# Sixteen more expert weight pieces cast to bfloat16 in memory, with shorter packets

**Trace summary.** How to read it: one execution, slowest core, us unless ns; L and a number is a source line. 1 busy time by engine, 2 the same in 40 slices (tenths; PEclk the granted TensorE clock), 3 DMA queues, 4 the chain that set the end, 5 groups by cost and what they waited for, 6 DMA issues and landing times.

```text
span 3366.3 us, 49766 instructions; the slowest of 8 cores (3347.7 to 3366.3 us)
## 1 busy us (share of the span) xinstructions
PE 2596.7 (77%) x17360; PEld 1602.6 (48%) x17360; DVE 1715.1 (51%) x4362; ACT 824.0 (24%) x1449; POOL 415.5 (12%) x647
## 2 busy tenths in 40 slices
PE   3868472788888888788978846378888988889883
PEld 2443131555655555555643323255555655556550
DVE  0658786544444333334555668653443444434558
ACT  3578451111111111110116646011111111111105
POOL 2401001111111111111000000111111111111004
PEclk9989695899999989998999979699999999999995
DMA  9958989999999999999999975699999999999972
GB/s 208 152 72 119 139 166 166 172 186 186 194 188 193 181 174 174 175 177 174 172 156 108 124 114 109 136 179 194 188 189 189 187 195 187 193 186 186 175 139 100
DMA packets 123963, 555.58 MB, mean 165 GB/s; under 512 B 15382, under 2 KB 53588, under 8 KB 72940
## 3 DMA queue, kind: packets, MB, share of 16 engines
q0 software_dynamic: 106176, 500.86, 88.3%
q1 hardware_dynamic: 17548, 51.54, 4.8%
HBM read 974.49 MB, written 61.92 MB: 308 GB/s over the span
## 4 chain that ended last, share of the span: by engine, by line
DMA 40%; PE 36%; DVE 9%; issue 7%; ACT 5%; POOLq 1%; POOL 1%; DVEq 0%; SPq 0%; another core or an unknown queue 0%; ACTq 0%
DMA wslot<-moe_w 37%; PE ps L928 7%; PE ps L979 7%; PE ps L972 6%; PE ps L993 6%; PE ps L1030 1%; PE ps L536 1%; PE ps L939 1%; DVE hit L1475 1%; DMA wslot<-mod_w 1%; DVE xres L1527 1%; PE ps L715 1%; PE ps L793 1%; POOLq L330 1%; DVE xc L1323 1%
## 5 line engine op out<-in xcount | busy, mean ns | idle before, releaser
L979 PE MATMUL ps<-xgT,wslot 128*128 128x256 bf16 x4096 | 583.9, 290 | 262.9 <-DMA wslot<-moe_w 262.8
L1564 DVE TENSOR_TENSOR hid<-silu,ps 128x256 bf16<-128x256 f32 x512 | 215.4, 421 | 949.9 <-ACT silu L1205 941.8
L1205 ACT ACTIVATE silu<-ps 128x256 f32<-128x256 f32 x512 | 196.7, 384 | 1768.6 <-PE ps L979 1768.4
L979 PEld LDWEIGHTS ps<-xgT,wslot 128*128 128x128 bf16 x4096 | 417.6, 103 | 354.8 <-issue 286.2
L972 PE MATMUL ps<-xgT,wslot 128*128 128x256 bf16 x4096 | 575.8, 287 | 11.3 <-DVE hid L1564 5.1
L993 PE MATMUL ps<-wslot,hid 128*128 128x512 bf16 x2048 | 481.1, 379 | 18.6 <-DVE hid L1564 18.6
L1525 DVE SCALAR_TENSOR_TENSOR xres<-xres,ps 128x512 f32<-128x512 f32 x512 | 348.8, 687 | 253.0 <-PE ps L928 252.5
L928 PE MATMUL ps<-yg,selT 128*128 128x512 bf16 x1920 | 458.6, 379 | 18.1 <-DVE xres L1525 10.9
L972 PEld LDWEIGHTS ps<-xgT,wslot 128*128 128x128 bf16 x4096 | 418.9, 103 | 98.3 <-issue 15.2
L293 POOL DMA_DIRECT2D wslot<-moe_w x345 | 186.3, 540 | 1414.4 <-PE ps L993 689.6
L993 PEld LDWEIGHTS ps<-wslot,hid 128*128 128x128 bf16 x2048 | 199.0, 98 | 260.8 <-issue 23.6
(11 more groups left out here) (266 smaller groups left out, 2527.9 us busy)
## 6 DMA issues: line engine op xcount, KB each, us to landing
wslot<-moe_w POOLq DMA_DIRECT2D x345, 1024.0 KB, 37.1
moe_half<-moe_w POOLq DMA_DIRECT2D x39, 1024.0 KB, 19.3
wslot<-moe_half POOLq DMA_DIRECT2D x39, 1024.0 KB, 29.8
wslot<-mod_w POOLq DMA_DIRECT2D x24, 1024.0 KB, 15.5
xst<-x_in SPq DMA_DIRECT2D x4, 2048.0 KB, 13.9
xres<-x_in SPq DMA_DIRECT2D x16, 512.0 KB, 3.9
xm_rows<-xm_tok SPq DMA_DIRECT2D x32, 256.0 KB, 14.2
y<-xres SPq DMA_DIRECT2D x16, 512.0 KB, 2.6
```

Source lines behind the costliest of these rows:

```text
L979: mm = e.matmul(ps[b][:, 256:512], wslot(p3)[:, dc, fc * 128:(fc + 1) * 128], xgT[e_ % 2][:, dc, :], start=dc == 0, stop=dc == KC - 1)
L1205: e.activation(out=s1[fc % 2], in_=ps[4 + fc % 2][:, 0:256], func=AF.Silu).then_inc(msem['silu'], 1)
L1564: e.tensor_tensor(out=hid[fg % 2][:, fc, :], in0=s1[fc % 2], in1=ps[4 + fc % 2][:, 256:512], op=ALU.mult).then_inc(msem['hid'], 1)
```

**Timings so far.**

| what | value |
|---|---|
| time, median of 3 runs | 3370.32 us (3355.88 to 3393.2) |
| span of the profiled execution (slowest core, 5) | 3366.3 us |
| spans of all cores in it | 3347.7 to 3366.3 us |
| TensorE busy | 2596.7 us, 77% |
| VectorE busy | 1715.1 us, 51% |
| GpSimd's DMA queue, time of its packets | 88.3% of 16 engines' span |
| chain that ended last: DMA, TensorE | 40%, 36% |
| of it, loads of float32 expert pieces | 37% |
| issues of float32 pieces into slots | 345 |
| casts in memory, and loads of their results | 39 and 39 |

**Task.**

```python
def expert_choice_moe(x, router_w, w1, w3, w2):
    cap = EC_FACTOR * T // N_EXPERTS
    aff = softmax((x @ router_w).astype(float32), axis=-1)
    gate, idx = top_k(swapaxes(aff, 1, 2), cap)
    xg = vmap(lambda xb, ib: xb[ib])(x, idx)
    hid = silu(einsum('becd,edf->becf', xg, w1)) * einsum('becd,edf->becf', xg, w3)
    yg = einsum('becf,efd->becd', hid, w2) * gate[..., None]
    return scatter_add(idx, yg)
```

**Patch.** There are 24 pieces cast for layer 0 in place of 14, and 31 for layer 1 in place of 25. The list is now filled by kind of piece first: w2's last piece of all experts from 1 on, then w2's second piece, then one of w3. The cast's DMA is given its two sides in another order: 256 runs of 2048 values, that is 8 KB read and 4 KB written each, in place of the contiguous piece. Of the casts for layer 0, nine in place of three are issued unpaced in the attention stage, and two more before GpSimd waits for the reload of `xres`; that wait is now for three of four loads on each semaphore. For layer 1 there is one more in the gating stage, and five more after it.

```diff
-NHALF = (14, 25)
+NHALF = (24, 31)
 
 def halved(l):
-    tags = [(e_, nm, fg) for e_ in range(1, NE) for nm, fg in (('w2', 1), ('w2', 3))]
-    tags += [(e_, 'w3', 2) for e_ in range(1, NE)]
+    tags = [(e_, nm, fg) for nm, fg in (('w2', 3), ('w2', 1), ('w3', 2)) for e_ in range(1, NE)]
     return sorted(tags[:NHALF[l]])
...
+        def short(piece):
+
+            return piece.rearrange("(a b) (c n) -> b c a n", b=16, c=2)
+
         def halve(e, n, paced):
...
-                e.dma_start(out=half_d[k], in_=W[l, e_, fg]).then_inc(half_st[k % 2], 16)
+                e.dma_start(out=short(half_d[k]), in_=short(W[l, e_, fg])).then_inc(half_st[k % 2], 16)
                 nhalf[0] += 1
...
             issue(e, 'modr0_3_1')
-            halve(e, 3, False)
+            halve(e, 9, False)
             meet(e, 'pool')
...
             halve(e, 3, False)
             meet(e, 'pool')
             issue(e, 'modr0_5_1')
+            halve(e, 2, True)
             for i in range(4):
-                e.wait_ge(xres_ld[i], 64)
+                e.wait_ge(xres_ld[i], 48)
             halve(e, NHALF[0] - nhalf[0], True)
             pool_moe(e, gp, 0)
             halve(e, 12, True)
...
             issue(e, 'w_out1_1')
-            halve(e, 9, True)
+            halve(e, 10, True)
             meet(e, 'pool')
             issue(e, 'modr1_5_1')
             halve(e, NHALF[0] + NHALF[1] - nhalf[0], True)
             pool_moe(e, gp, 1)
```

**After the run.** New time over old: 1.0148, so slower.

The changed kernel took 3413.52 us (median of 4 runs, 3405.07 to 3447.47), the kernel before 3374.89 us beside it (4 runs, 3355.88 to 3393.2). The ratio is 1.0148, with a 95% interval of 1.0102 to 1.0195: slower by 1.5%, where I had forecast about 1% faster. The ratios here are worked out over the fast runs on both sides and need not equal the quotient of the two medians beside them (1.0114 here), and the highest of the four runs, 3447.47 us, had one die at a granted clock of 0.84 in place of 0.90.

What follows compares the result with a forecast made beforehand. It took the DMA engines to set the pace in the mixtures. A saving of 46 us there (29 + 17) less 10 us of costs elsewhere gave 36 us, so 3334 us, range 3308 to 3364 us.

Steps and rivals of the forecast that it cites:

- The saving in the mixtures: Both mixtures: each added cast piece saves about 2.9 us of DMA time, 29 us in layer 0, 17 us in layer 1.
- The nine casts "should fit" into idle DMA time: Attention: nine casts of about 10 us take 90 us of a stretch with DMA share 0.72 and should fit.
- The six more casts for layer 1: Ahead of layer 1's mixture: five more casts take 50 us of a stretch with DMA share 0.56 and should fit.
- The cost ahead of layer 0's mixture: Costs set against the saving: 6 us at the reload of xres, 4 us on rows and stages meeting more traffic.
- The term for the reload: Reload of xres, on the chain with 8.88 and 7.53 us: two casts ahead of the wait cost 6 us.
- that for the rows: Rows and stages that meet more traffic: 4 us of added cost.
- Shorter packets as neutral: Casts' DMA in shorter packets: counted as neutral, no term in the sum.
- The way to a slower result: Meetings wait for 55 casts at 14 us, not 10: about 70 us on the chain, 3395 us; slower by over 1%: 0.08.

**Why the time went up.**

**The main cause.** Nine casts of expert weights in place of three were issued without a pace in the attention stage, ahead of the meeting of all five engines that ends it. GpSimd enters the meeting with a drain instruction, which lasted until its last DMA had landed. On core 5 that was 111.8 us in place of 54.5 us, with ScalarE, the last of the others, there at 226 us and the stage over at 280 us. The stage took 116.0 us in place of 64.6 us, mean of the cores. With six of the nine moved a few lines down, behind the meeting, and nothing else changed, the attention took 63.0 us and the kernel fell from a ratio to before of 1.0148 to 0.9984. That is no gain either: in that run the mixtures gave back 40.9 us, and the recurrence and the stretch ahead of layer 0's mixture took 38.1 us more than before.

**The saving in the mixtures** was forecast as 2.9 us a piece: 29 us in layer 0 and 17 us in layer 1. It measured 28.1 us and 11.1 us. For layer 0 the step was right, and two variants with fewer cast pieces put a piece at 3.2 us and 3.1 us. In layer 1 six pieces brought 1.85 us each; why less was not tested. The order in which pieces are chosen changed together with their number, and no run has the one without the other.

**The nine casts "should fit" into idle DMA time.** This is the step that failed. I set 90 us of casts against a stretch with a DMA share of 0.72, which was mostly that of the recurrence, the stage after the one in which the casts are issued. The stage that holds them was 65.6 us long at a share of 0.87, which leaves 8.5 us for six more casts of about 10 us, and its seven DMAs landed 8 us before its end. I also looked for spare bandwidth alone, when the question was the deadline: what GpSimd issues ahead of a meeting must land before it. In place of fitting, the casts made the attention 51.4 us longer. The six more casts for layer 1 did fit: the stretches between the mixtures took 434.7 us in place of 435.3 us.

**The cost ahead of layer 0's mixture** was forecast as 6 us at the reload of xres, which VectorE waits for, and 4 us on rows of parameters and on stages that meet more traffic. The stretch from the reload to the first expert matmul grew by 31.7 us. The term for the reload was near: VectorE's waits for it grew from 9.8 to 18.4 us. The mis-sized term is that for the rows. GpSimd issued seven paced casts in a row in place of five, started 6 us later, so that the first expert loads came 36 us later after the stage's start; a row of parameters on SyncE's queue then landed after 66.0 us, and VectorE waited 28.0 us for it in place of 6.9 us. GpSimd's drain at the next meeting (53.1 us, to 667 us) ended at the same time as VectorE's. With four fewer casts there VectorE did not wait for the row, and the stretch took 188.8 us in place of 215.1 us. Why the row took so long to land beside the casts and the loads was not tested by itself. Nor was the looser wait of GpSimd for the reload, for three of four loads on each semaphore.

**Shorter packets as neutral**: right for the whole time, within what the ratios tell. With the casts written as contiguous pieces again the kernel was at 1.0121 (1.0027 to 1.0215), against 1.0148. In the parts they are not neutral: with contiguous casts VectorE waited 56.0 us for the reload of xres in place of 18.4 us, and not at all for the row of parameters.

**The way to a slower result** that I named was a cast at 14 us in place of 10 us, so that meetings wait. The meeting did wait, but for the number of casts: the first of the nine landed at about 205.8 us and the last at about 279.6 us (start of issue plus time to landing), 9.2 us apart in the mean, and the three of the kernel before 9.7 us apart. So a cast in short packets was no dearer there.

**The account**, in the mean of the cores: +51.4 and +31.7 us ahead of layer 0's mixture, -28.1 and -11.1 us in the mixtures, -4.2 us elsewhere, in all +39.7 us; the medians differ by 38.6 us.

**What to carry to other kernels.**

Before more DMAs are put into a stage, read when the other engines reach the meeting behind it and when the last DMA of the issuing engine lands; the spare time is the gap between that landing and the arrival of the other engines (8 us here), not the idle share of the DMA engines. A transfer that nobody needs soon is best issued just behind a meeting, where it has the whole next stage to land. The meeting behind the recurrence has the same pattern in both kernels: three casts are issued just ahead of it, and in the kernel before, on core 5, GpSimd's drain ended at 412.3 us and SyncE's, behind a store, at 412.9 us, with VectorE done at 397.6 us. No run moved these three. Casting a piece ahead of time cost 9 to 10 us of DMA time and saved about 3 us where it was used, so it pays only in time that is otherwise idle, and each added one uses that up.

**What the runs showed that was not expected.**

The end of the kernel has two lengths. The 16 stores of y are issued over 68.1 us on some cores and over 48.4 us on others, in every kernel, the one before too (5 of 8 cores long in it and in the changed one, 4, 4, 2 and 1 in the four variants). A 20 us window of core 0 in it, of the kernel before and then of the run with six casts left out:

```profile
3300.00:3320.00 20.00, 7.46 (x16) 1.56 (x16) 19.11 (x34) 10.39 (x17) 9.38 (x4) 0.50 0.27 111
```

```profile
3301.00:3321.00 20.00, 11.39 (x26) 2.33 (x24) 18.66 (x49) 15.71 (x25) 20.00 (x7) 0.50 0.39 159
```

The granted clock is 0.50 of full speed, the 1.2 GHz level, in both, and VectorE is busy in both; yet 16 matmuls are done in one and 26 in the other. In the long form the chain alternates between TensorE and VectorE, 4.8 us a tile; in the short form it runs over GpSimd's additions, 3.3 us a tile. What picks the form was not found. It moves a whole time by up to 20 us without any change in the code, which is why the experiments above are also read at the last w1 matmul.
